# Differential attention on eight cores: the query projection split around a block's first values, keys projected ahead of values

### What does this kernel compute?

```python
def differential_attention(q1, q2, k1, k2, v, lam, slopes):
    def one_block(args):
        i, q1b, q2b = args
        alibi = -slopes[:, None, None] * jnp.abs(qpos[:, None] - kpos[None, :])[None]
        p1 = softmax(einsum('bhqd,bhkd->bhqk', q1b, k1) * scale + alibi)
        p2 = softmax(einsum('bhqd,bhkd->bhqk', q2b, k2) * scale + alibi)
        w = (p1 - lam * p2)
        return einsum('bhqk,bhkd->bhqd', w, v)
    ...
# then, per head: o_diff = rmsnorm(o_diff, diff_subln) * (1.0 - lam_init)
```

### What does the change do?

Three orders change; no arithmetic does.

- TensorE: the first four of the eight matmuls of a q job go ahead of the values products of a block's unit 0; the others follow the values products of units 1 and 2, two each. They were in units 0 to 3, two each.
- The k job takes the place of the v job (units 5 to 8), and the v job that of the k job (units 10 to 13).
- VectorE: the three copies that empty the accumulators (`raw`) are now apart from the rest of `block_end`, and `free_q` goes between the two. `free_k` and `free_v` change places. ScalarE's program is as it was.

```diff
-            for kind in ("q", "v", "k", "T"):
+            for kind in ("q", "k", "v", "T"):
...
             def jobs(U):
                 blk, kt = U // 16, U % 16
-                if kt < 4 and blk < 15:
-                    job_q(blk, [2 * kt, 2 * kt + 1])
+                if 1 <= kt <= 2 and blk < 15:
+                    job_q(blk, [2 * kt + 2, 2 * kt + 3])
...
-                    job_v(blk, [2 * (kt - 5), 2 * (kt - 5) + 1])
+                    job_k(blk, [2 * (kt - 5), 2 * (kt - 5) + 1])
                 if blk < 12 and 10 <= kt <= 13:
-                    job_k(blk, [2 * (kt - 10), 2 * (kt - 10) + 1])
+                    job_v(blk, [2 * (kt - 10), 2 * (kt - 10) + 1])
...
                 if U + 2 < 256:
                     scores(U + 2)
+                if U % 16 == 0 and U < 240:
+                    job_q(U // 16, range(4))
                 values(U)
                 jobs(U)
...
-            def block_end(blk):
-
+            def raw(blk):
                 for b in range(3):
                     c = slice(387 * b, min(387 * b + 387, 1032))
                     e.tensor_copy(out=dAf[:, c], in_=banks[b][:, 0:c.stop - c.start]
                                   )._wait_ge(sm["d_acc"], 3 * (blk - 1) + b + 1).then_inc(sm["d_raw"], 1)
+
+            def block_end(blk):
                 e.reciprocal(out=drc, in_=dA[:, :, :, 128])._wait_ge(sm["d_raw"], 3 * blk).then_inc(sm["d_rc"], 1)
...
             for blk in range(16):
                 if blk:
-                    block_end(blk)
+                    raw(blk)
                 if blk < 15:
                     free_q(bk(7), blk + 1, JOB["q", blk])
+                if blk:
+                    block_end(blk)
+                if blk < 12:
+                    free_k(bk(7), blk // 4 + 1, blk % 4, JOB["k", blk])
+                if blk:
+                    normed(blk)
                 if blk < 12:
                     free_v(bk(7), blk // 4 + 1, blk % 4, JOB["v", blk])
                 if blk:
-                    normed(blk)
-                if blk < 12:
-                    free_k(bk(7), blk // 4 + 1, blk % 4, JOB["k", blk])
-                if blk:
                     free_t(blk)
+            raw(16)
             block_end(16)
```

### What did one profiled run look like?

One profiled execution on the slowest core, in us unless ns is written; L12 is line 12 of the kernel. 1 busy time (PEld: TensorE's weight loads), 2 busy tenths in 40 slices (PEclk: granted clock), 3 DMA queues, 4 the chain that ended last, 5 costly groups with the idle time before them and its releaser, 6 DMA issues.

```text
span 1864.9 us, 28862 instructions; the slowest of 8 cores (1862.0 to 1864.9 us)
## 1 busy us (share of the span) xinstructions
PE 1786.2 (96%) x11712; PEld 920.7 (49%) x11712; DVE 789.1 (42%) x1314; ACT 721.6 (39%) x996; POOL 136.8 (7%) x165
## 2 busy tenths in 40 slices
PE   4899999999999999999999999999999999999998
PEld 2444434444554455544666666654454444444443
DVE  1334241432743256655454544445553242414228
ACT  5430101021753266642477777862362101010115
POOL 1010000000010110024000000002100100000000
PEclk9899999999999999999999999999999999999999
DMA  9442233412152433055010201007601513234004
GB/s 203 107 58 33 27 54 46 57 23 24 24 52 23 46 35 48 6 52 49 9 18 2 18 2 18 1 1 85 80 16 31 73 18 37 43 46 57 1 1 181
DMA packets 128479, 79.48 MB, mean 43 GB/s; under 512 B 68768, under 2 KB 116160, under 8 KB 128352
## 3 DMA queue, kind: packets, MB, share of 16 engines
q0 software_dynamic: 123328, 59.06, 27.1%
q1 hardware_dynamic: 5024, 18.58, 2.9%
HBM read 128.28 MB, written 8.39 MB: 73 GB/s over the span
## 4 chain that ended last, share of the span: by engine, by line
PE 90%; DVE 3%; ACT 3%; DMA 2%; issue 1%; POOL 0%; DVEq 0%; ACTq 0%; POOLq 0%
PE P L432 16%; PE B L404 15%; PE P L700 9%; PE P L413 8%; PE B L413 8%; PE B L1127 6%; PE B L711 4%; PE P L1111 4%; PE B L849 3%; DMA R<-ffn_w_up 2%; PE P L1325 2%; PE B L845 2%; PE B L585 1%; PE B L1062 1%; PE B L1071 1%; PE B L882 1%
## 5 line engine op out<-in xcount | busy, mean ns | idle before, releaser
L445 ACT ACTIVATE R<-B 128x512 f32<-128x512 f32 x176 | 105.1, 597 | 697.8 <-PE B L404 697.7
L404 PE MATMUL B<-hT,R 128*128 128x512 bf16 x1408 | 337.6, 383 | 13.5 <-DMA R<-ffn_w_up 11.4
L432 PE MATMUL P<-R 128*128 128x512 bf16 x1408 | 313.0, 379 | 1.0 <-DVE xs L478 0.3
L1202 ACT ACTIVATE R<-P 128x1024 bf16<-128x1024 f32 x256 | 255.1, 1024 | 89.9 <-PE P L1111 45.6
L404 PEld LDWEIGHTS B<-hT,R 128*128 128x128 bf16 x1408 | 137.9, 98 | 181.8 <-issue 21.0
L478 DVE SCALAR_TENSOR_TENSOR xs<-P,xs 128x512 f32<-128x512 f32 x256 | 176.9, 691 | 112.8 <-PE P L432 112.1
L432 PEld LDWEIGHTS P<-R 128*128 128x128 bf16 x1408 | 132.1, 97 | 175.5 <-issue 28.9
L700 PE MATMUL P<-hT,R 128*128 128x512 bf16 x768 | 181.8, 381 | 0.0
L1127 PE MATMUL B<-R 128*128 128x129 bf16 x2048 | 163.3, 221 | 10.4 <-DVE R L1237 8.2
L464 DVE TENSOR_TENSOR R<-B,R 128x512 bf16<-128x512 f32 x88 | 60.9, 692 | 256.1 <-PE B L413 248.7
L413 PE MATMUL B<-hT,R 128*128 128x512 bf16 x704 | 168.6, 383 | 0.0
(11 more groups left out here) (157 smaller groups left out, 1678.2 us busy)
## 6 DMA issues: line engine op xcount, KB each, us to landing
R<-ffn_w_gate POOLq DMA_DIRECT2D x22, 512.0 KB, 9.4
R<-ffn_w_up POOLq DMA_DIRECT2D x22, 512.0 KB, 12.1
R<-ffn_w_down POOLq DMA_DIRECT2D x6, 1536.0 KB, 20.0
y<-R SPq DMA_DIRECT2D x16, 512.0 KB, 2.7
R<-w_in POOLq DMA_DIRECT2D x28, 256.0 KB, 8.1
xs<-x SPq DMA_DIRECT2D x3, 2048.0 KB, 16.5
R<-w_gate POOLq DMA_DIRECT2D x24, 256.0 KB, 5.0
R<-nab POOLq DMA_DIRECT2D x4, 768.0 KB, 8.6
```

The lines of the kernel that those rows point to most:

```text
L404: ins = e.matmul(pg, lhsT=wgs[s][sl][:, k, cc * 128:(cc + 1) * 128], rhs=hT[:, k, n * 512:(n + 1) * 512], start=(k == 0), stop=(k == KD - 1))
L432: ins = e.matmul(bk(4 + d % 2), lhsT=actT[:, c, t * 128:(t + 1) * 128], rhs=wds[gi % 2][:, c, j * 512:(j + 1) * 512], start=(c == 0), stop ...
L445: e.activation(out=sgs[u % 2], in_=bk(u % 2), func=AF.Silu)._wait_ge(sm[f"f{s}_gate"], u + 1).then_inc(sm[f"f{s}_silu"], 1)
L1202: e.activation(out=dE[U % 3], in_=pairs[U % 2][:, :], func=AF.Exp, bias=-SLOPES[blk // 4] * 512.0 * abs(kt // 4 - blk % 4))._wait_ge(sm["d ...
```

### How long did it take before?

| what | value |
|---|---|
| time, median of 3 | 1865.89 us (1865.65 to 1867.03) |
| profiled execution | 1866.58 us, span of its slowest core 1864.9 us |
| differential attention in that span | about 911 to 1251 us |
| PE busy, whole span | 1786.2 us (96%) |
| ACT busy, DVE busy | 721.6 us (39%), 789.1 us (42%) |
| granted clock of TensorE over 908 to 911, 911 to 914, 914 to 917, 917 to 920 us | 1.00, 0.80, 0.63, 1.00 |
| exponential of one unit (L1202) | 1.02 us |
| starts of the exponentials in units with a q job | 959.42, 960.74, 962.06 us |

### What did the forecast say?

The prediction took TensorE, the stage's busiest engine, to set the pace; 14 x 2.8 us net loss a block less 4.7 us at head changes is +34 us, plus 18 us of clock, giving 1918 us, range 1894 to 1932 us.

### Faster or slower?

The kernel now needs 2.8% more time.

The changed kernel took 1920.53 us (median) beside 1865.97 us for the kernel before on the same chip: a ratio of 1.0279, 95% interval 1.0245 to 1.0314. It is 2.8% slower; the two medians lie 54.6 us apart. The profiled execution is the one of 1920.53 us; the spans of its cores run from 1908.2 to 1918.9 us, at mean granted clocks of 0.987 to 0.979 (before: 1862.0 to 1864.9 us, 0.995 to 0.992).

The account below looks back on a forecast made before the run.

Parts of the forecast that it names:

- The mechanism: ScalarE's norm step behind unit 6's exponential: comes up at 962.2, waits 3.9 us for VectorE's reduction, ending near 966.1.
- The size of TensorE's stall: TensorE, two units ahead at most, stalls almost as long as ScalarE's 3.9 us wait; net loss 2.8 us a block.
- The gain at a block's start: Four q matmuls fill TensorE's wait for the accumulator copies: 1.0 us less in each of 14 blocks.
- The gain at the three head changes: Scores stood 1.6 us behind the key copies; keys done early remove that, 4.7 us.
- Both gains together: Block starts and three head changes: 14 + 4.7 us less.
- the strongest way to the other side: ScalarE reaches its norm step late enough, or TensorE's lead hides the late reduction: 1847 us; chance of faster 0.05.
- The clock: After TensorE stalls near 3.8 us, lowered granted clock loses up to 14 x 1.7 = 24 us, 18 counted.

### Why was the prediction right?

The measured time, 1920.53 us, lies 2.5 us from the 1918 us that were predicted, inside the range of 1894 to 1932 us, and the change made the kernel slower as forecast. The main cause is VectorE's new order: a block's normalisation now comes after the copies that empty the whole q job, a wait of ScalarE for it now lasts 3.8 us a block, and TensorE stalls behind it. With the normalisation put back ahead of the q copies, and everything else of the change kept, the kernel took 1852.57 us instead of 1920.53; with the new order put into the old kernel alone, that took 1958.81 us instead of 1867.27.

- **The mechanism: ScalarE waits in its queue for a reduction that comes late.** The prediction moved the end of VectorE's reduction to about 3.9 us behind the end of unit 6's exponential, after which ScalarE's norm step (two small functions that need the reduction) stands in its queue. The trace shows that step waiting 3.48 to 4.39 us in each of 14 blocks, 52.7 us in all. With only that step moved from unit 6 to unit 11, VectorE being as late as ever, the kernel took 1851.07 us. So the lateness is harmless until a wait for it stands ahead of ready work in an engine's queue: unit 7's exponential had its scores begun at 964.63 and ran at 970.14. The Trainium skill, in "Perfetto Trace Analysis", section "Tensor Engine Instruction (MATMUL, LD_WEIGHTS)", says that ScalarE and VectorE are "strict FIFO"; this trace agrees, with those two times. In the block shown the reduction ends at 969.66 and unit 6's exponential at 965.40, 4.3 us apart; the mean wait over 14 blocks is 3.8 us.
- **The size of TensorE's stall.** The prediction let TensorE stall "almost as long" as ScalarE waits, 3.8 us a block. The changed kernel's two rows of TensorE waiting for exponentials sum to 49.1 us, those of the kernel with ScalarE's step moved to unit 11 to 1.5 us (0.8 and 0.7): 47.6 us, or 3.4 us a block. The stall was taken 0.4 us too long, 5.6 us over 14 blocks.
- **The gain at a block's start.** Four q matmuls fill TensorE's wait for the accumulator copies. That was put at 1.0 us for each of 14 blocks. With VectorE's order put back, ScalarE's norm steps of blocks 1 and 2 are 20.14 us apart (944.94 to 965.08); before they were 20.99 us apart (941.99 to 962.98). The gain is 0.85 us. TensorE's q matmuls still wait some 0.3 us for the job bank: the two scores matmuls ahead start at 957.86 there, the q matmuls at 958.60, 0.74 us later, and where TensorE waits for nothing the next matmuls start 0.43 us after such a pair (956.75 and 957.18).
- **The gain at the three head changes.** The scores no longer wait for key copies there. That was put at 4.7 us. The spacing of the norm steps across the first head change went from 23.41 us (984.31 to 1007.72) to 20.84 us (985.58 to 1006.42), 2.57 us less; 0.85 of that is the block's start, so 1.7 us at each of three, 5.1 us.
- **Both gains together.** They are 14.7 us by the run with VectorE's order put back (1867.27 less 1852.57) and 16.2 us by the run with ScalarE's step at unit 11. The prediction had 18.7 us; the strongest way to the other side, in which only the gains stay, was priced at 1847 us, and the two kernels that realise it took 1852.57 and 1851.07 us.
- **The clock.** The prediction took from one 2.4 us wait of before that a lowered clock loses 1.7 us of work, and counted 18 us of a possible 24. Between the kernel with ScalarE's step at unit 11 and the changed one lie 69.5 us, of which 47.6 are stalls; the other 21.9 us are put down to the clock. The changed trace has a direct comparison. Two stretches lie at the same place of their heads, and both end with a ScalarE wait of 3.68 us: from the norm step at 1072.49 to that at 1097.94, 25.45 us, and from 1174.65 to 1198.45, 23.80 us. Only behind the first did the clock fall (0.81 over 1071 to 1080 us, 1.00 over 1174 to 1183 us): 1.65 us for one fall. A longer fall costs more: the same stretch in the first head (969.70 to 995.99) took 26.29 us, 2.49 more, with 0.62 over 969 to 978 us. In that very block core 1 of the same execution, whose clock stayed at 1.00, took 23.80 us (966.23 to 990.03) behind a ScalarE wait of 4.30 us. On the slowest core 12 of 14 stalls were followed by a fall, eight at 0.81 and four at 0.62 over 9 us: by these two prices 23.2 us (an estimate), beside the 21.9.

The medians agree with the sum of these terms, though the clock's is what was left over: 47.6 + 21.9 - 14.7 = 54.8 us, beside 54.6 measured (the terms are from two chips, on which the kernel before took 1865.97 and 1867.27 us). The traces taken alone say the same. From the end of TensorE's first wait for an exponential in the stage to the start of the last norm step there are 337.8 us before (913.16 to 1250.95), 392.8 after the change (912.14 to 1304.97) and 321.3 with ScalarE's step at unit 11 (915.39 to 1236.66). So the gains are 16.5 us there, and the loss is 71.6 us, 47.6 of stalls and 24.0 beside them. The forecast hit closer than its parts: stalls of 3.8 us x 14 = 53.2 less gains of 18.7 plus 18 of clock made 52.5 us. The stalls were 5.6 us too long, the gains 4.0 us too large and the clock 3.9 us too small. The first error is up and the two others are down, so that the total came within 2.5 us is in part luck.

The norm steps of the changed kernel's slowest core behind these readings, in blocks 2, 3, 6, 7, 10 and 11 (timeline, with ScalarE's wait in brackets), and its windows over blocks 2, 6 and 10 (the granted clock is the third number from the end):

```profile
969.70 0.30 ACT L1197 ACTIVATE stat<-stat,epsb 128x4 f32<-128x4 f32 x1 [4.29 <-DVE stat L1253]
995.99 0.30 ACT L1197 ACTIVATE stat<-stat,epsb 128x4 f32<-128x4 f32 x1 [3.68 <-DVE stat L1253]
...
1072.49 0.30 ACT L1197 ACTIVATE stat<-stat,epsb 128x4 f32<-128x4 f32 x1 [4.39 <-DVE stat L1253]
1097.94 0.30 ACT L1197 ACTIVATE stat<-stat,epsb 128x4 f32<-128x4 f32 x1 [3.68 <-DVE stat L1253]
...
1174.65 0.30 ACT L1197 ACTIVATE stat<-stat,epsb 128x4 f32<-128x4 f32 x1 [4.27 <-DVE stat L1253]
1198.45 0.30 ACT L1197 ACTIVATE stat<-stat,epsb 128x4 f32<-128x4 f32 x1 [3.68 <-DVE stat L1253]
```

```profile
969.00:978.00 9.00, 6.71 (x48) 4.88 (x49) 1.80 (x3) 4.99 (x7) 0.00 (x0) 0.62 0.32 32
...
1071.00:1080.00 9.00, 5.92 (x48) 4.30 (x49) 2.76 (x5) 5.00 (x7) 0.00 (x0) 0.81 0.39 38
...
1174.00:1183.00 9.00, 6.75 (x84) 5.42 (x85) 2.69 (x4) 7.22 (x9) 0.00 (x0) 1.00 0.28 28
```

Core 1 of the same execution over the same part of block 2,

```profile
965.00:974.00 9.00, 6.18 (x76) 4.96 (x77) 3.23 (x5) 6.64 (x9) 0.00 (x0) 1.00 0.35 36
```

and its norm steps of blocks 2 and 3:

```profile
966.23 0.30 ACT L1197 ACTIVATE stat<-stat,epsb 128x4 f32<-128x4 f32 x1 [4.30 <-DVE stat L1253]
990.03 0.30 ACT L1197 ACTIVATE stat<-stat,epsb 128x4 f32<-128x4 f32 x1 [3.68 <-DVE stat L1253]
```

The norm steps behind the two gains, in blocks 1, 3 and 4 (block 2 is at 962.98 and 965.08), first in the kernel before, then with VectorE's order put back:

```profile
941.99 0.29 ACT L1195 ACTIVATE stat<-stat,epsb 128x4 f32<-128x4 f32 x1
...
984.31 0.29 ACT L1195 ACTIVATE stat<-stat,epsb 128x4 f32<-128x4 f32 x1
...
1007.72 0.29 ACT L1195 ACTIVATE stat<-stat,epsb 128x4 f32<-128x4 f32 x1
```

```profile
944.94 0.29 ACT L1197 ACTIVATE stat<-stat,epsb 128x4 f32<-128x4 f32 x1
...
985.58 0.30 ACT L1197 ACTIVATE stat<-stat,epsb 128x4 f32<-128x4 f32 x1
...
1006.42 0.30 ACT L1197 ACTIVATE stat<-stat,epsb 128x4 f32<-128x4 f32 x1
```

### What carries over to other kernels?

When work is reordered on one engine, ask which other engines wait for what is now later, and what stands behind that wait in their queues. Here a 4 us chain on an engine that is busy 41% of the time cost 70 us, though moving one waiting instruction five units down its own queue makes the same lateness free and leaves the change's real gain of 0.8 to 0.9%. A stall of TensorE of some us is priced with what follows it: in this stage a fall of the clock behind one added 1.65 us or, where it lasted longer, 2.49 us to the 3.4 us of the stall itself.

### What did the runs show of the hardware?

- Stalls of like length were not followed by like clocks. In the changed kernel two of 14 stalls (in blocks 10 and 11, where ScalarE waited 4.27 and 3.68 us) left the granted clock at 1.00, and 12 did not. With ScalarE's step one unit later, the stall in block 2 (ScalarE's wait 3.38 us) was followed by a lower clock and that in block 10 (3.34 us) was not. The short waits of before (1.6 us, at three head changes) were never followed by one, the 2.4 us wait at the stage's start was (0.80 and 0.63 over 911 to 917 us). The clock was one of two levels where a window is short enough to show it: 0.50 over 971 to 975 us, 1.00 over 977 to 979 us. The Trainium skill, in "TensorE: Matmul & The Clock Gate", section "What's actually happening", names two states of the clock, 1.2 and 2.4 GHz; this trace agrees, with those two values.
- The same block of the same execution runs at different speed on different cores. Behind ScalarE waits of 4.29 and 4.30 us, the stretch from block 2's norm step to block 3's took 26.29 us on core 0 (0.62 over 9 us) and 23.80 us on core 1 (1.00). Where the clock read 0.81 the like stretch took 25.45 us.
- So cores that run the same program drift apart. After the change the eight spans lie from 1908.2 us (clock 0.987) to 1918.9 us (0.979), 10.7 us apart; before they were 2.9 us apart. The metric takes the slowest, here the one with the lowest mean clock.
